# Splitting the contraction of one projection into two row halves

**Profile.** How to read it: one execution, slowest core, us unless ns; L and a number is a source line. 1 busy time by engine, 2 the same in 40 slices (tenths; PEclk the granted TensorE clock), 3 DMA queues, 4 the chain that set the end, 5 groups by cost and what they waited for, 6 DMA issues and landing times.

```text
span 580.5 us, 8782 instructions; the slowest of 8 cores (579.4 to 580.5 us)
## 1 busy us (share of the span) xinstructions
PE 568.2 (98%) x3432; PEld 528.3 (91%) x3432; DVE 404.7 (70%) x562; ACT 294.3 (51%) x415; POOL 48.6 (8%) x59
## 2 busy tenths in 40 slices
PE   7999999999999999999999999999999999999995
PEld 6899999999999999999999999979998887888884
DVE  4998556567786666666444444598778758999983
ACT  4623222224455555554333333375667658878871
POOL 5200000015200000000011111170000000000001
PEclk8999999999999999999999999999999999999998
DMA  8964334344544544545445544489966548999971
GB/s 230 337 199 130 110 109 118 130 122 157 155 140 149 156 147 146 145 146 149 147 154 152 158 149 145 145 256 330 340 187 184 178 146 234 328 345 326 317 262 36
DMA packets 31289, 108.75 MB, mean 187 GB/s; under 512 B 3600, under 2 KB 5136, under 8 KB 31248
## 3 DMA queue, kind: packets, MB, share of 16 engines
q1 hardware_dynamic: 31248, 108.19, 59.7%
HBM read 107.66 MB, written 0.52 MB: 186 GB/s over the span
## 4 chain that ended last, share of the span: by engine, by line
PE 94%; DVE 4%; DMA 1%; ACT 0%; SPq 0%; issue 0%; DVEq 0%; ACTq 0%
PE bank L463 21%; PE bank L466 21%; PE bank L462 21%; PE bank L471 7%; PE bank L473 7%; PE bank L472 7%; PE bank L642 2%; DMA w_raw<-weights 1%; DVE xn_lo L1004 1%; PE bank L644 1%; DVE w_lo L1000 1%; PE score_banks L604 1%; PE bank L696 1%; PE turn_banks L616 1%; DVE w_lo L1034 1%; PE bank L664 1%
## 5 line engine op out<-in xcount | busy, mean ns | idle before, releaser
L1000 DVE TENSOR_TENSOR w_lo<-w_raw,w_hi 128x1024 fp32r<-128x1024 f32 x173 | 210.9, 1239 | 31.3 <-ACT w_hi L786 28.9
L786 ACT CAST w_hi<-w_raw 128x1024 fp32r<-128x1024 f32 x173 | 175.7, 1044 | 27.2 <-PE bank L466 21.1
L462 PE MATMUL bank<-xn_hi,w_hi 128*128 128x320 f32 (+1 forms) x432 | 140.7, 326 | 0.0
L466 PE MATMUL bank<-xn_lo,w_hi 128*128 128x320 f32 (+1 forms) x432 | 140.5, 325 | 0.0
L463 PE MATMUL bank<-xn_hi,w_lo 128*128 128x320 f32 (+1 forms) x432 | 140.1, 324 | 0.0
L466 PE MATMUL bank<-z_lo,w_hi 128*128 128x320 f32 x320 | 98.9, 309 | 0.0
L462 PE MATMUL bank<-z_hi,w_hi 128*128 128x320 f32 x320 | 98.9, 309 | 0.0
L463 PE MATMUL bank<-z_hi,w_lo 128*128 128x320 f32 x320 | 98.9, 309 | 0.0
L462 PEld LDWEIGHTS bank<-xn_hi,w_hi 128*128 128x128 f32 x432 | 81.7, 189 | 2.2 <-issue 0.2
L463 PEld LDWEIGHTS bank<-xn_hi,w_lo 128*128 128x128 f32 x432 | 81.5, 189 | 2.2 <-issue 0.2
L466 PEld LDWEIGHTS bank<-xn_lo,w_hi 128*128 128x128 f32 x432 | 81.1, 188 | 1.8
(11 more groups left out here) (200 smaller groups left out, 838.3 us busy)
## 6 DMA issues: line engine op xcount, KB each, us to landing
w_raw<-weights SPq DMA_DIRECT2D x173, 512.0 KB, 3.6
h_raw<-weights SPq DMA_DIRECT2D x15, 512.0 KB, 8.1
xq_raw<-weights SPq DMA_DIRECT2D x10, 512.0 KB, 8.5
h<-x_t SPq DMA_DIRECT2D x8, 225.0 KB, 7.8
w_raw<-weights SPq DMA_DIRECT2D x4, 256.0 KB, 7.9
gfin<-gain_final SPq DMA_DIRECT2D x1, 512.0 KB, 13.2
out_q<-final SPq DMA_DIRECT2D x2, 192.0 KB, 2.4
far_dist<-dist SPq DMA_DIRECT2D x1, 320.0 KB, 7.8
```

Of the source, the lines that this page charges most:

```text
L462: pe.matmul(out, w_hi[:, hi_slot(p), w], hi[:, k, cols], start=begins, stop=False)
L466: mm = pe.matmul(out, w_hi[:, hi_slot(p), w], lo[:, k, cols], start=False, stop=ends)
L786: act.copy(w_hi[:, hi_slot(p), :], panel_raw(p)).then_inc(hi_done, 1)
L1000: dve.tensor_tensor(panel_lo(p), panel_raw(p), w_hi[:, hi_slot(p), :].bitcast(F32), ALU.subtract).then_inc(lo_done, 1)
```

**Old kernel.**

- median of 3 runs: 582.59 us (582.44 to 583.2)
- span of the profiled execution: 580.5 us (cores 579.4 to 580.5 us)
- PE busy: 568.2 us, 98%
- PE weight loads busy: 528.3 us, 91%
- DVE busy: 404.7 us, 70%
- ACT busy: 294.3 us, 51%
- matmuls on z_hi or z_lo, 128x320: 3 lines, x320 each, mean 309 ns
- chain that ended last: PE 94%, DVE 4%, DMA 1%
- mean granted clock, core 7: 0.990

**Task.**

```python
D_MODEL, SEQ, DEPTH, D_FF = 1024, 512, 2, 4096
def reference(...):
    for l in range(DEPTH):
        if l == 0:
            h = h + short_conv_mixer(rmsnorm(h, norm_mix[0]), w_a_in[0], conv_w[0], w_a_out[0])
        else:
            # queries from h, keys and values from rmsnorm(h, norm_kv) @ w_kv, three dilated windows
            h = h + o @ w_o[0]
        hn = rmsnorm(h, norm_mlp[l])
        h = h + jnp.square(jax.nn.relu(hn @ w_up[l])) @ w_down[l]
    return rmsnorm(h, norm_final)
```

**Change tried.** Each matmul over 128 rows becomes two over 64 rows, with the same weights' upper and lower halves. The upper goes to the bank of before, the lower to one of the two `score_banks`. VectorE copies the lower sum out of its bank, adds the upper to it, and then multiplies.

```diff
+        def bottom_bank(j):
+            return score_banks[:, j % EARLY * HALF:j % EARLY * HALF + MAIN]
...
+            def row_halves_still(p, outs, hi, lo, chunks, cols, first, last, hi_ready=None, ready=None, ready0=0):
+                for n, k in enumerate(chunks):
+                    if hi_ready is not None:
+                        pe.wait_ge(hi_ready, ready0 + k + 1)
+                    w = slice(n * P, (n + 1) * P)
+                    begins, ends = first and n == 0, last and n == len(chunks) - 1
+                    for rows, out in zip((TOP, BOTTOM), outs):
+                        pe.matmul(out, w_hi[rows, hi_slot(p), w], hi[rows, k, cols], start=begins, stop=False)
+                    for rows, out in zip((TOP, BOTTOM), outs):
+                        pe.matmul(out, panel_lo(p)[rows, w], hi[rows, k, cols], start=False, stop=False)
+                    if ready is not None:
+                        pe.wait_ge(ready, ready0 + k + 1)
+                    for rows, out in zip((TOP, BOTTOM), outs):
+                        mm = pe.matmul(out, w_hi[rows, hi_slot(p), w], lo[rows, k, cols], start=False, stop=ends)
+                return mm
...
                 pe.wait_ge(*freed(u - BANKS))
+                if j >= EARLY:
+                    pe.wait_ge(*freed(u - EARLY))
+                outs = bank(u)[:, 0:MAIN], bottom_bank(j)
...
-                    weights_still(p, bank(u)[:, 0:MAIN], z_hi, z_lo, range(q * KC, (q + 1) * KC), slice(0, MAIN),
+                    row_halves_still(p, outs, z_hi, z_lo, range(q * KC, (q + 1) * KC), slice(0, MAIN),
...
-                    dve.tensor_tensor(tmp2[:, 0:MAIN], bank(u)[:, 0:MAIN], rstd2[:, 0:MAIN],
-                                      ALU.mult).then_inc(dve_freed, 1)
+                    step(dve.tensor_copy(tmp2[:, 0:MAIN], bottom_bank(j)))
+                    dve.tensor_tensor(tmp2[:, 0:MAIN], bank(u)[:, 0:MAIN], tmp2[:, 0:MAIN],
+                                      ALU.add).then_inc(dve_freed, 1)
                     dve.wait_ge(*freed(u))
+                    step(dve.tensor_tensor(tmp2[:, 0:MAIN], tmp2[:, 0:MAIN], rstd2[:, 0:MAIN], ALU.mult))
                     dve.tensor_tensor(h[:, j, 0:MAIN], h[:, j, 0:MAIN], tmp2[:, 0:MAIN], ALU.add).then_inc(h_ready, 1)
```

More of the change, by code:

```diff
@@ L551, in _ @@
                     pe.wait_ge(lo_done, p + 1)
-                    weights_still(p, bank(u)[:, 0:MAIN], z_hi, z_lo, range(q * KC, (q + 1) * KC), slice(0, MAIN),
-                                  first=q == 0, last=q == FC // KC - 1, hi_ready=zhi_done if j == 0 else None,
-                                  ready=z_ready if j == 0 else None,
-                                  ready0=KC).then_inc(panel_done, 1)
+                    row_halves_still(p, outs, z_hi, z_lo, range(q * KC, (q + 1) * KC), slice(0, MAIN),
+                                     first=q == 0, last=q == FC // KC - 1, hi_ready=zhi_done if j == 0 else None,
+                                     ready=z_ready if j == 0 else None,
+                                     ready0=KC).then_inc(panel_done, 1)
             def turn_queries(g):
```

**Forecast.** The prediction took TensorE to bound the kernel where the change acts. 768 pairs saving 7.5 to 10 ns each gave 5.8 to 7.6 us, with perhaps 0.2 us for the mode; forecast 575.8 us, range 573.8 to 584.

**Outcome.** New time over old: 1.0022, so close to no change.

The kernel with the change took 584.15 us (median of 14 runs) beside 582.6 us before (14 runs): ratio 1.0022, 95% interval 1.0014 to 1.003. By that ratio it is slower by about 1.3 us (0.8 to 1.7 us), by the two medians by 1.5 us, where 575.8 us had been predicted. One of the 14 runs, at 614.62 us, ran with a lower clock on one die and is left out of the ratio.

The account below looks back on a forecast made before the run.

Parts of the forecast that it names:

- That TensorE bounds the stage, at 146.7 ns a matmul, and that the two halves run side by side: Down projection: 768 back-to-back matmuls, 112.6 us, bound the kernel there; both halves of a pair start together.
- That the gap between matmuls shrinks from 13 ns to 3 when the rows are split: Down projection: a pair takes 136 to 139 ns instead of 146.7, saving 5.8 to 7.6 us over 768 pairs.
- That the later stages pass on what TensorE saves: Stages after the down projection: TensorE leads them and finished panels trigger weight loads, so all shifts earlier.
- That nothing waits for VectorE's added steps: Last bank: xq_lo ready 3.3 us after TensorE's last start instead of 2.3, needed only after 4.9 us.
- That entering and leaving the split costs 0.2 us: Both ends of the down projection: entering and leaving the row-split mode costs perhaps 0.2 us.
- The named way to a slower kernel, two banks that can't both be written or weights that come late: Down projection: a pair takes over 146.7 ns; at 160 ns the kernel takes 593 us; slower overall had chance 0.17.
- The price given for fully serial halves, 680 us: Down projection: if the two halves of each pair ran fully serially, the kernel would take about 680 us.

**Why the prediction was wrong.**

The kernel became 1.3 us slower (ratio 1.0022, 1.0014 to 1.003), where 6.8 us less had been forecast. The main cause: TensorE's rate did not change. A pair of 64-row matmuls over 320 columns follows the last after 146.7 ns, exactly as one 128-row matmul did. With no gain to set against them, two small costs remain: about 0.9 us by which the query projection got longer because VectorE's two added steps after the last block delay GpSimd's sums, for which TensorE waits, and about 0.4 us for entering and leaving the split. Their sum, 1.3 us, is read from traces and lies in the middle of the 0.8 to 1.7 us that the timed runs give.

- **That TensorE bounds the stage, at 146.7 ns a matmul, and that the two halves run side by side:** right. The halves start 10 ns apart. The Trainium skill, "TensorE: Matmul & The Clock Gate", section The mechanism, says that tiles with different row groups overlap, so the trace agrees; the start distance it draws is about 4 ns, and this trace has 10 ns in fp32r. Overlap only makes two half matmuls as cheap as one whole, though.

- **That the gap between matmuls shrinks from 13 ns to 3 when the rows are split:** this step failed, and it was the whole gain (5.8 to 7.6 us). It was read from f32 matmuls of 128 columns in the attention, 110 ns for a pair and 117.5 ns for all rows. The second figure was a misreading: it divided by 16 the time from the first of 16 matmuls to the first of another form behind them. The 16 start 111 ns apart (466.87 to 468.54 us, 15 intervals), and the step to the other form took 0.21 us. Read so, the attention's own rows had shown no gain from the split. With every form run in long stretches of the down projection, the split changed nothing: 320 columns took 146.7 ns in fp32r as a pair, as a half alone and as all rows, and 269 ns per pass in f32 in all three forms; 128 columns took 111 to 112 ns in f32 and fp32r, split or whole. The gap is 13.4 ns in fp32r and 2.5 ns in f32 at 320 columns: it goes with the type, so even a gain in f32 would not by itself have spoken for fp32r. At 128 columns there is besides a floor of 111 ns that hides gaps of this size: fp32r, which streams twice as fast as f32, takes just as long there.

- **That the later stages pass on what TensorE saves:** not tested, as nothing was saved. The loss was passed on: from the last query matmul of w_hi with xq_hi to the end it is 184.4 us before and 184.2 us after.

- **That nothing waits for VectorE's added steps:** this failed too. The slack was worked out for xq_lo alone, the rounding rest of the query inputs, and rightly for it. But GpSimd's sum of squares starts from the same h. Before, it was done 0.37 us before TensorE's matmuls on it started; the two steps of about 0.53 us each used that up and left a wait. On whole rows, with those steps alone added, the kernel had a ratio of 1.0019 (1.0003 to 1.0035), and the query projection's matmuls spanned 20.5 us instead of 19.5. With the split kept and those steps taken out (the lower half of the sum is then left out), they spanned 19.4 us, and the ratio was 0.999 (0.9977 to 1.0004).

- **That entering and leaving the split costs 0.2 us:** right in kind, under-sized, and taken from no row; the traces show 0.4 us. (The forecast of 6.8 us less did not subtract it either.) Half of it stands in the length of the down projection: 112.63 us with whole rows, with or without the added steps, and 112.84 us with the split, with or without them. No timed run confirms the 0.4 us by itself.

- **The named way to a slower kernel, two banks that can't both be written or weights that come late:** did not happen. A half alone is no faster than a pair, so the second half costs nothing. The kernel was slower for a smaller reason that the prediction had dismissed. The price given for fully serial halves, 680 us, was also too low: another 146.7 ns for each of 768 matmuls makes 695 us.

What stays open: what TensorE does in the 13.4 ns of an fp32r matmul, and what makes the floor of 111 ns at 128 columns. Every matmul in these stretches loads new weights of 128 columns first, so the weight loads are a candidate for the floor; no run varied them.

**What to carry to other kernels.**

Before pricing a gap from a grouped row, take the starts of its first and its last member and divide by one less than their number; the distance to the next group holds the change between the two, here 0.21 us instead of 0.11. Check too that the rows are above the floor of their size: here 128 columns took 111 to 112 ns in both types, as pairs and over all rows, so such rows could not speak for 320 columns. In every form measured here, splitting a full contraction into row halves buys no TensorE time, since at 320 columns a half alone takes as long as the whole, and it adds a second bank to read and a mode to enter and leave. When an epilogue grows by two steps, look at every engine that starts from its result: the slack that counts is the smallest one (0.37 us on GpSimd), not that of the first consumer.

**What was not expected of the hardware.**

- fp32r matmuls with new weights each time start 111 to 112 ns apart at 128 columns, 119 ns at 256 (14 intervals from 396.76 to 398.43 us of the kernel before), 146.7 ns at 320, and 0.23 us at 512 (the query matmuls from 396.06 to 396.53 us). At the full clock of 2.4 GHz the columns alone are 106.7, 133.3 and 213 ns for the last three, so about 13 ns stay on top at 256 and 320; at 128 columns, 53.3 ns, the distance is a floor instead.
- f32 over the same 320 columns: 269 ns per pass and two passes, so 3.7 times fp32r.
- A change of form costs about 0.1 us more than the usual distance, in one step or two: 0.21 us instead of 0.11 from 128*128 to 128*64 in the attention, and twice 0.1 us from 128*128 to 64*128 at the start of the down projection.
- With the three upper halves of a chunk ahead of its three lower halves in the program, the two halves still start within 10 ns of each other (354.82 and 354.83 us), and where this order begins, the first lower half starts ahead of the first upper one (350.29 and 350.43 us): a matmul on one row group starts ahead of earlier ones on the other. The Trainium skill, "TensorE: Matmul & The Clock Gate", section The mechanism, says that matmuls keep program order in start and end; in this trace the starts don't, across row groups, and the measurement decides.
